# Scan of a hybrid layer: log decays from cumulative sums in DRAM and GpSimd differences, instead of TensorE products

## The chip, the cores and the metric

The kernel runs on one core of a Trainium2 chip. Its time is the device time of one execution in microseconds; the median of three runs before the change is 2723.74 us (2723.49 to 2727.6). Profile and trace come from one more execution.

## The reference

One layer (sequence 256, width 2048, batch 1): adaLN-modulated input, one combined input projection, a Mamba-2 SSD branch and a latent-attention branch, sigmoid gates, an output projection, a post-norm, then PEER retrieval and a second post-norm. The change is in the SSD scan, which for each of 64 heads (8 groups of 8) computes

```python
a_cs = jnp.cumsum(ad, axis=-1)                  # ad = dt * a, the log decays
decay = segsum_exp(ad)                          # exp(cs[l] - cs[s]) for s <= l, else 0
cb = jnp.einsum('bclgn,bcsgn->bgcls', cc, bc)
y_diag = jnp.einsum('bghcls,bcsghp->bclghp', cb[:, :, None] * decay, xdt)
```

plus the part that is carried over from earlier tokens. The kernel works with two blocks of 128 tokens instead of the reference's chunks of 64, which gives the same sums.

## The kernel before

The stages follow one another: setup, low-rank projections, attention, MLA output, SSD scan, gates, SSD output, mix, PEER. Each engine has its own instruction stream, in program order, and the streams meet at semaphores; nothing is reordered at run time.

Weights arrive in units of 1 MB through SP's queue into four `raw` buffers. For each unit ScalarE makes the rounded high part `whi` (`hi`, L1167), VectorE the rest `wlo` (`lo`, L1602), and TensorE multiplies: `channel_unit` (48 products of 256 columns, L725 to L731) or `token_unit` (24 of 512 columns, L700 to L706). `whi` of a unit may start once TensorE has finished the unit two before it.

The SSD stage has eight groups. In each, TensorE runs ten units: 0 to 3 for the group's x channels, 4 and 5 for B and C, 6 to 9 for z. After unit 2 it turns the previous group's y (L995). After unit 6 it turns x, after unit 7 it makes the three cb products, after unit 9 the y products (L986, L988), which end with `y_done`. VectorE, in this order: adaLN accumulation of quarter 0 (`ada2`, L1651), wlo of unit 4, quarter 1, wlo of unit 5, the convolution of x (L1923, L1930), wlo of unit 6, the convolution of B, wlo of 7, that of C, wlo of 8 and 9, then the mask and scaling of the decays (L1955), quarters 2 and 3, and the y epilogue.

The decays: GpSimd multiplies the upper triangle by the log decays of four heads (`rad`, L2327, 128x512, two buffers). TensorE's product with the strict triangle (L943) gives the differences in PSUM, two pieces after unit 2 and two after unit 3. ScalarE takes the exponential of each piece into `mt` (L1361): two pieces, then whi of unit 5, two pieces, then whi of unit 6. GpSimd also issues the loads of `w_ada` for the adaLN rows (L2299), two DMAs of 512 KB for a quarter, each of which waits until VectorE has read the buffer two DMAs earlier; and it scales x by dt, by the decay to the block's end and by D (L2336, L2339, L2342), once x is turned.

Of the kernel before, what the change touches and what calls it, by code (L numbers as in the profile page):

```python
# [8 lines left out]
F32 = mybir.dt.float32  # L9
# [4 lines left out]
ALU = mybir.AluOpType  # L14
# [120 lines left out]
def build(nc, a, out, stop="all"):  # L135
    ctx = ExitStack()
    with ctx:
        KB = 1024

        def at(name, offset, shape, dt=F32):  # L140
            return nc.alloc_sbuf_tensor_at(name, shape, dt, offset=SBUF_START + int(offset))
# [10 lines left out]
        def sem(name):  # L152
            return ctx.enter_context(nc.semaphore(name))
# [102 lines left out]
        rad = at("rad", 182 * KB, [P, 2, 4, P])  # L256
# [212 lines left out]
        rad_ready = sem("rad_ready")  # L469
        cb_done = sem("cb_done")  # L470
        cb_read = sem("cb_read")
        diff_done = sem("diff_done")
# [77 lines left out]
        ada_rows = nc.dram_tensor("ada_rows", (1, ADA_ALL * W), F32, kind="Internal").ap()  # L550
        x1_kept = nc.dram_tensor("x1_kept", (SEQ, D), F32, kind="Internal").ap()
# [125 lines left out]
        def _(pe):  # L677
# [67 lines left out]
            pe.sem_inc(diff_done, 2)  # L745
# [167 lines left out]
            if on("mla"):  # L913

                pe.wait_ge(adt_ready, 1)
                pe.wait_ge(o_read, 4)
                mm(aux[:, 2, 0:HEADS], strict, adt[:, 0, :], start=True, stop=True)
                mm(aux[:, 2, HEADS:2 * HEADS], upper, adt[:, 1, :], start=True, stop=True).then_inc(cum_ready, 1)
                pe.wait_ge(row_ready, ADA_MLA + 1)
                for s in range(4):  # L920
                    for q in range(4):

                        pe.wait_ge(o_split, q + 1)
                        token_unit(U_MLA, 4 * s + q, 0, 0, oT_hi, oT_lo, 4 * q, DC - 1, block_tiles(1 - s % 2))
                        if s and q == 0:
                            if s > 1:
                                pe.wait_ge(row_ready, ADA_MLA + s)
                            sum_slab(aux[:, 0, :], (s - 1) % 2, ADA_MLA + s - 1)
                pe.wait_ge(row_ready, ADA_MLA + 4)
                sum_slab(aux[:, 0, :], 1, ADA_MLA + 3)  # L930
            if on("ssd"):
                def ssd_pair(i, first):
                    for g in range(2):
# [3 lines left out]
                        def log_decays(ks):  # L937

                            for k in ks:
                                pe.wait_ge(rad_ready, grp * 4 + (k + 1))  # L940
                                if k >= 2:
                                    pe.wait_ge(decay_exp, grp * 4 + (k - 1))
                                mm(aux[:, 3 - k % 2, :], strict, rad[:, k % 2, :, :].rearrange("p h l -> p (h l)"),  # L943
                                   start=True, stop=True).then_inc(diff_done, 1)

                        for q in range(4):
                            channel_unit(U_SSD, u + q, i, N_SSD, h_hi, h_lo, 4 * q, DC - 1, slab_tiles(bx))
                            if q == 0 and grp:

                                sum_slab(aux[:, 2, :], 1 - g, grp - 1 + ADA_SSD)  # L950
                            if q == 2:

                                pe.wait_ge(row_ready, grp + (ADA_SSD + 1))
                                if not (first and g == 0):
                                    turn_y(grp)
                                log_decays((0, 1))
                            if q == 3:
                                log_decays((2, 3))
# [16 lines left out]
                        pe.wait_ge(decay_exp, grp * 4 + 4)  # L975
# [183 lines left out]
        def _(act):  # L1159
# [168 lines left out]
            if on("mla"):  # L1328
# [5 lines left out]
                F(fromst[:, :], aux[:, 2, HEADS:2 * HEADS], ACT.Exp).then_inc(decay_ready, 1)  # L1334
# [17 lines left out]
            if on("ssd"):  # L1352
                def ssd_pair(i, first):
                    for g in range(2):
# [3 lines left out]
                        def decays(ks):  # L1358
                            for k in ks:
                                act.wait_ge(diff_done, grp * 4 + (k + 3))  # L1360
                                F(mt[:, k // 2, 4 * (k % 2):4 * (k % 2) + 4, :].rearrange("p h l -> p (h l)"),  # L1361
                                  aux[:, 3 - k % 2, :], ACT.Exp).then_inc(decay_exp, 1)
# [230 lines left out]
        def _(dve):  # L1593
# [308 lines left out]
            if on("ssd"):  # L1902

                SSD_STEPS = 25 + DC - 1

                def ssd_pair(i, first):
                    for g in range(2):
# [42 lines left out]
                        V.tensor_copy(cbm[:, 2, :], aux[:, 2, 2 * P:3 * P]).then_inc(cb_read, 1)  # L1950
# [11 lines left out]
                        dve.wait_ge(y_done, grp + 1)  # L1962
# [322 lines left out]
        def _(pool):  # L2285
# [23 lines left out]
            if on("ssd"):  # L2309
# [6 lines left out]
                with pool.Fori(0, 4) as i:  # L2316
                    S.enter(i, 4)
                    for g in range(2):
# [3 lines left out]

                        for k in range(4):
                            if k == 2:
                                ada2(grp + ADA_SSD, 1, True)
                            pool.wait_ge(diff_done, grp * 4 + (k + 1))
                            G.tensor_tensor(rad[:, k % 2, :, :], upper.unsqueeze(1).broadcast_to([P, 4, P]),  # L2327
                                            adt[:, k // 2, ds(hd + 4 * (k % 2), 4)].unsqueeze(2).broadcast_to([P, 4, P]),
                                            ALU.mult).then_inc(rad_ready, 1)
# [17 lines left out]
                S.leave(4)  # L2347
# [133 lines left out]
```

## Time and profile before

| | |
|---|---|
| median of 3 runs | 2723.74 us |
| profiled execution, device time | 2723.15 us |
| its span in the trace | 2721.5 us |
| TensorE busy | 2358.4 us (87%) |
| VectorE busy | 2066.6 us (76%) |
| ScalarE busy | 1004.1 us (37%) |
| GpSimd busy | 886.4 us (33%) |
| chain that ended last, by engine | TensorE 60%, VectorE 26%, issue 5%, ScalarE 4%, DMA 4%, GpSimd 1% |

Busy times are sums over the span; an engine can be full in one stage and idle in another, so the stage in question has to be read by itself. A row of the windows view does that: after the stretch and its length it gives busy us (and instructions) of PE (TensorE), PEld (its weight loads), DVE (VectorE), ACT (ScalarE) and POOL (GpSimd), then TensorE's granted clock as a share of full speed, the busy share of the DMA engines and GB/s. The chain is followed back from the last instruction, at each step to what released it or to the instruction before it on its engine.

### The profile page before, as it was taken

Reading aid. Unit: us, or ns where it says so; the run is one execution under the profiler, and the core shown is the slowest. Engines: PE = TensorE matmul, PEld = TensorE weight load, DVE = VectorE, ACT = ScalarE, POOL = GpSimd, SP = SyncE. Lnnn points to the kernel's source line nnn. Section 1 sums busy time; section 2 is a strip of 40 time slices with the busy share of each in tenths; the row PEclk is TensorE's granted clock in tenths of the full one; section 3 lists DMA queues with packets and bytes.
Section 4 is the critical chain, followed back from the end, with each engine's and each line's share of the span. In section 5 each row is a group of like instructions: output and inputs, shape, how many; then the busy total and the mean of one; then the engine's idle time right before and its main releaser. Section 6 shows DMA issues by size and latency. Waiting matters only on the chain.

```text
span 2721.5 us, 34294 instructions
## 1 busy us (share of the span) xinstructions
PE 2358.4 (87%) x12516; PEld 1882.4 (69%) x12516; DVE 2066.6 (76%) x2519; ACT 1004.1 (37%) x1412; POOL 886.4 (33%) x745
## 2 busy tenths in 40 slices
PE   4799999999999999999969767666666699999994
PEld 3688877888888887888869766656656664444441
DVE  7777789788888786554576899999999786665577
ACT  2255443344444444433343223227776750000000
POOL 0000011222222220000001566656666654444354
PEclk9799999999999999999989887787787799999997
DMA  9767679566666665555745999999999879999996
GB/s 386 290 223 248 226 247 343 208 214 212 216 217 217 217 213 181 210 189 191 281 157 210 352 413 419 420 406 387 407 405 402 335 277 413 414 413 414 414 412 252
DMA packets 144869, 819.88 MB, mean 301 GB/s; under 512 B 16680, under 2 KB 19360, under 8 KB 70480
## 3 DMA queue, kind: packets, MB, share of 16 engines
q0 software_dynamic: 93200, 477.21, 44.8%
q1 hardware_dynamic: 48480, 335.95, 33.2%
q10 hardware_dynamic: 3040, 4.68, 0.5%
q8 instruction: 99, 1.62, 0.2%
q14 instruction: 50, 0.41, 0.0%
HBM read 813.55 MB, written 4.23 MB: 300 GB/s over the span
## 4 chain that ended last, share of the span: by engine, by line
PE 60%; DVE 26%; issue 5%; ACT 4%; DMA 4%; POOL 1%; ACTq 0%; DVEq 0%; POOLq 0%
PE aux L1148 15%; DVE rrow L2176 11%; PE ps L700 8%; PE ps L701 7%; PE ps L706 7%; PE ps L725 4%; PE ps L726 4%; PE ps L731 4%; DVE rrow_first L2176 2%; DVE acc L1651 2%; DMA ada_in<-in_p_ada 1%; DVE wlo L1602 1%; DVE ada_acc L1671 1%; PE aux L986 1%; DMA vden<-in_p_vd 1%
## 5 line engine op out<-in xcount | busy, mean ns | idle before, releaser
L1602 DVE TENSOR_TENSOR wlo<-raw,whi 128x2048 fp32r<-128x2048 f32 x216 | 499.6, 2314 | 296.0 <-ACT whi L1167 285.5
L1167 ACT ACTIVATE whi<-raw 128x2048 fp32r<-128x2048 f32 x216 | 412.1, 1910 | 660.1 <-PE ps L706 385.8
L2206 DVE SCALAR_TENSOR_TENSOR ps<-vrow,acc,ps 128x1024 f32<-128x1024 f32 x235 | 302.7, 1288 | 176.6 <-DMA vrow<-in_p_vg,acc 160.6
L2385 POOL DMA_INDIRECT rrow<-in_peer_u,acc x222 | 361.0, 1626 | 221.2 <-DVE dots L2176 116.3
L2176 DVE CUSTOM_DVE_ANT_0 rrow<-rrow,h 128x2048 f32<-128x2048 f32 x175 | 390.9, 2288 | 6.7 <-DMA rrow<-in_peer_u,acc 6.2
L2385 POOL DMA_INDIRECT vrow<-in_p_vg,acc x256 | 250.2, 978 | 255.2 <-DVE ps L2206 184.9
L1090 PE MATMUL aux<-hT,rT 128*128 128x128 f32 x1792 | 237.8, 296 | 66.0 <-ACT rT L1496 65.8
L2299 POOL DMA_DIRECT2D ada_in<-in_p_ada x128 | 69.3, 542 | 667.5 <-DVEq L1758 527.0
L1090 PEld LDWEIGHTS aux<-hT,rT 128*128 128x128 f32 x1792 | 230.3, 212 | 75.4 <-issue 59.6
L725 PE MATMUL ps<-h_hi,whi 128*128 128x256 f32 x1040 | 264.1, 294 | 0.1
L700 PE MATMUL ps<-whi,h_hi 128*128 128x512 f32 x576 | 234.2, 407 | 27.6 <-ACT whi L1167 26.8
L726 PE MATMUL ps<-h_lo,whi 128*128 128x256 f32 x1040 | 253.5, 284 | 0.0
L1148 PE MATMUL aux<-vden,wt 128*128 128x512 f32 x512 | 240.6, 592 | 0.0
L701 PE MATMUL ps<-whi,h_lo 128*128 128x512 f32 x576 | 229.3, 398 | 0.0
L1651 DVE SCALAR_TENSOR_TENSOR acc<-ada_in,csil,acc 128x512 f32<-128x512 f32 x240 | 184.8, 770 | 34.3 <-DMA ada_in<-in_p_ada 22.1
L725 PEld LDWEIGHTS ps<-h_hi,whi 128*128 128x128 f32 x1040 | 200.3, 193 | 12.9 <-issue 12.4
L726 PEld LDWEIGHTS ps<-h_lo,whi 128*128 128x128 f32 x1040 | 200.5, 193 | 5.5 <-issue 5.5
L1182 ACT ACTIVATE st<-st,con 128x2 f32<-128x2 f32 (+1 forms) x18 | 5.2, 294 | 507.5 <-DVE st L1629 507.2
L1148 PEld LDWEIGHTS aux<-vden,wt 128*128 128x128 f32 x512 | 97.4, 190 | 122.9 <-issue 122.9
L1496 ACT ACTIVATE rT<-ps 128x1024 f32<-128x1024 f32 x112 | 110.7, 1021 | 176.4 <-PE ps L1080 173.6
L1080 PE MATMUL ps<-con,rrow 128*128 128x128 f32 x752 | 131.4, 349 | 46.4 <-DMA rrow<-in_peer_u,acc 46.2
L1112 PE MATMUL aux<-oh 128*128 128x128 f32 x512 | 85.7, 328 | 93.4 <-ACT oh L1542 89.5
(357 smaller groups left out, 4300.7 us busy)
## 6 DMA issues: line engine op xcount, KB each, us to landing
raw<-in_p_in SPq DMA_DIRECT2D x104, 1024.0 KB, 4.9
ada_in<-in_p_ada POOLq DMA_DIRECT2D x128, 512.0 KB, 5.0
vden<-in_p_vd SPq DMA_DIRECT2D x64, 1024.0 KB, 8.0
ada_in<-in_p_ada SPq DMA_DIRECT2D x32, 1024.0 KB, 9.3
raw<-in_p_so SPq DMA_DIRECT2D x32, 1024.0 KB, 4.7
raw<-in_p_mo SPq DMA_DIRECT2D x16, 1024.0 KB, 7.1
raw<-in_p_bc SPq DMA_DIRECT2D x16, 1024.0 KB, 6.2
raw<-in_p_mix SPq DMA_DIRECT2D x16, 1024.0 KB, 4.8
```

The source lines that it names most:

```text
L700: mm(outs[b], x_hi[:, k, t], hi[:, kc, 0:width], start=(k == 0), stop=False)
L701: mm(outs[b], x_lo[:, k, t], hi[:, kc, 0:width], start=False, stop=False)
L725: mm(o, wh, x_hi[:, k, :], start=(k == 0 and first), stop=False, skip_group_check=True)
L726: mm(o, wh, x_lo[:, k, :], start=False, stop=False, skip_group_check=True)
L1090: last = mm(aux[:, 3, j * P:j * P + P], rT[:, kc, :], hT[b][:, kc, :], start=(kc == 0), stop=(kc == DC - 1), skip_group_check=True)
L1148: last = mm(aux[:, 2 * b + n, :], wt_column(b, 2 * u + q), vden[:, u % 4, q, n * W:n * W + W], start=(u == 0 and q == 0), stop=(u == NVU - ...
L1167: F(whi[:, n % 2, :, 0:cols_], raw[:, n % 4, :, 0:cols_], ACT.Copy).then_inc(hi_ready, 1)
L1602: V.tensor_tensor(wlo[:, n % 2, :, 0:cols_], raw[:, n % 4, :, 0:cols_], whi[:, n % 2, :, 0:cols_].bitcast(F32), ALU.subtract).then_inc(lo_ ...
L1651: last = V.scalar_tensor_tensor(acc_, tile[:, kc, :], csil[:, k:k + 1], acc_, ALU.mult, ALU.add)
L2176: last = V.tensor_tensor_reduce(row, row, h2[:, b, :], 1.0, 0.0, ALU.mult, ALU.add, dots[:, k, e:e + 1])
L2206: last = V.scalar_tensor_tensor(o, row, w, o, ALU.mult, ALU.add)
L2385: return G.indirect_dma_start(out=dst, out_offset=None, in_=table, in_offset=bass.IndirectOffsetOnAxis(ap=eid_all[:, r:r + 1], axis=0))
```

## The change

In the MLA stage TensorE makes four more small products behind the two that were there: the cumulative sums of both blocks, with tokens in the partitions (into `cs`, which takes over the tile of `sin2`) and with heads in the partitions (into `csT`). ScalarE copies both out of PSUM and stores `csT` to a DRAM tensor `cs_rows`, one row of 128 for each block and head. In each group GpSimd then broadcasts the eight rows of each block to all partitions, straight into `mt`, and subtracts the column `cs` from each head's 128x128 piece, clamped to at most 0. ScalarE's exponential works in place. `rad` and TensorE's difference products are gone. The broadcasts write `mt`, so they wait for the previous group's `y_done`. GpSimd's loop over group pairs is written out.

```diff
                 mm(aux[:, 2, 0:HEADS], strict, adt[:, 0, :], start=True, stop=True)
-                mm(aux[:, 2, HEADS:2 * HEADS], upper, adt[:, 1, :], start=True, stop=True).then_inc(cum_ready, 1)
+                mm(aux[:, 2, HEADS:2 * HEADS], upper, adt[:, 1, :], start=True, stop=True)
+                for b in range(BLK):
+                    mm(aux[:, 3, b * HEADS:(b + 1) * HEADS], upper, adt[:, b, :], start=True, stop=True)
+                    last = mm(aux[0:HEADS, 1, b * P:b * P + P], adt[:, b, :], upper, start=True, stop=True)
+                last.then_inc(cum_ready, 1)
...
-                        def log_decays(ks):
-
-                            for k in ks:
-                                pe.wait_ge(rad_ready, grp * 4 + (k + 1))
-                                if k >= 2:
-                                    pe.wait_ge(decay_exp, grp * 4 + (k - 1))
-                                mm(aux[:, 3 - k % 2, :], strict, rad[:, k % 2, :, :].rearrange("p h l -> p (h l)"),
-                                   start=True, stop=True).then_inc(diff_done, 1)
-
...
-                                log_decays((0, 1))
-                            if q == 3:
-                                log_decays((2, 3))
...
-                        pe.wait_ge(decay_exp, grp * 4 + 4)
...
-                F(fromst[:, :], aux[:, 2, HEADS:2 * HEADS], ACT.Exp).then_inc(decay_ready, 1)
+                F(fromst[:, :], aux[:, 2, HEADS:2 * HEADS], ACT.Exp)
+                F(cs[:, :, :].rearrange("p b h -> p (b h)"), aux[:, 3, 0:BLK * HEADS], ACT.Copy)
+                F(csT[:, :, :].rearrange("h b l -> h (b l)"), aux[0:HEADS, 1, 0:BLK * P], ACT.Copy).then_inc(decay_ready, 1)
+                act.wait_ge(decay_ready, 1)
+                for b in range(BLK):
+                    nc.scalar.dma_start(cs_rows[b * HEADS:(b + 1) * HEADS, :], csT[:, b, :]).then_inc(cs_kept, 16)
...
-                                act.wait_ge(diff_done, grp * 4 + (k + 3))
-                                F(mt[:, k // 2, 4 * (k % 2):4 * (k % 2) + 4, :].rearrange("p h l -> p (h l)"),
-                                  aux[:, 3 - k % 2, :], ACT.Exp).then_inc(decay_exp, 1)
+                                act.wait_ge(diff_ready, grp * 4 + (k + 1))
+                                m = mt[:, k // 2, 4 * (k % 2):4 * (k % 2) + 4, :].rearrange("p h l -> p (h l)")
+                                F(m, m, ACT.Exp).then_inc(decay_exp, 1)
...
-                with pool.Fori(0, 4) as i:
-                    S.enter(i, 4)
+                pool.wait_ge(cs_kept, 16 * BLK)
+                for i in range(4):
                     for g in range(2):
                         grp = i * 2 + g
                         ada2(grp + ADA_SSD, 0, True)
                         hd = i * 2 * HG + g * HG
 
+                        pool.wait_ge(y_done, grp + 1)
+                        for b in range(BLK):
+                            G.dma_start(mt[:, b].rearrange("p h l -> p (h l)"),
+                                        cs_rows.rearrange("(b h) l -> b (h l)", b=BLK)[b:b + 1, ds(hd * P, HG * P)]
+                                        .broadcast_to([P, HG * P])).then_inc(cs_in, 16)
+                        ada2(grp + ADA_SSD, 1, True)
+                        pool.wait_ge(cs_in, grp * 32 + 32)
                         for k in range(4):
-                            if k == 2:
-                                ada2(grp + ADA_SSD, 1, True)
-                            pool.wait_ge(diff_done, grp * 4 + (k + 1))
-                            G.tensor_tensor(rad[:, k % 2, :, :], upper.unsqueeze(1).broadcast_to([P, 4, P]),
-                                            adt[:, k // 2, ds(hd + 4 * (k % 2), 4)].unsqueeze(2).broadcast_to([P, 4, P]),
-                                            ALU.mult).then_inc(rad_ready, 1)
+                            for h in range(4 * (k % 2), 4 * (k % 2) + 4):
+                                m = mt[:, k // 2, h, :]
+                                last = G.tensor_scalar(m, m, cs[:, k // 2, hd + h:hd + h + 1], 0.0, ALU.subtract, ALU.min)
+                            last.then_inc(diff_ready, 1)
                         ada2(grp + ADA_SSD, 2, True)
```

On VectorE the copy of `cbm` is now counted among its own steps (`SSD_STEPS` 26 for 25), and its wait for `y_done` is one higher, since TensorE adds one at its start.

## Rows read from the trace of the kernel before

**Rows 1.** Windows, one a group: busy us, instructions by engine, clock, DMA, GB/s.

```profile
687.00:755.00 68.00, 67.44 (x448) 59.99 (x446) 55.11 (x64) 31.86 (x33) 19.90 (x17) 1.00 0.61 208
...
sum 550.00, PE 545.15 PEld 485.69 DVE 438.99 ACT 249.22 POOL 154.89; mean PE 68.14 PEld 60.71 DVE 54.87 ACT 31.15 POOL 19.36
```

**Rows 2.** Tile rad: ns min/median/max, first and last start us.

```profile
L943 PE MATMUL aux<-rad,con x64: 590/592/595, 497.4 to 988.0; 128*128 128x512 f32 x64
L2327 POOL TENSOR_TENSOR rad<-con,adt x32: 1029/1514/2519, 479.7 to 984.4; 128x512 f32<-128x512 f32 x32
```

**Rows 3.** Chain that ended last, one group: start us, us, what.

```profile
703.71 1.72 PE aux L943 x4
...
724.40 0.29 PE ps L700
...
751.38 0.91 PE aux L988 x2
```

**Rows 4.** TensorE's waits in the scan stage: total us, times, longest.

```profile
PE aux L995 <- DVE yg L1980: 4.0, 7, 0.6
PE ps L700 <- DVE wlo L1602: 0.8, 1, 0.8
```

**Rows 5.** VectorE's timeline, one group: start us, us, what, idle before.

```profile
705.61 2.29 DVE L1602 TENSOR_TENSOR wlo<-raw,whi 128x2048 fp32r<-128x2048 f32 x1 [0.23 <-DVE acc L1651]
708.50 3.99 DVE L1651 SCALAR_TENSOR_TENSOR acc<-ada_in,csil,acc 128x512 f32<-128x512 f32 x4 [0.59 <-DMA ada_in<-in_p_ada]
713.15 2.29 DVE L1602 TENSOR_TENSOR wlo<-raw,whi 128x2048 fp32r<-128x2048 f32 x1 [0.67 <-ACT whi L1167]
...
721.86 2.28 DVE L1602 TENSOR_TENSOR wlo<-raw,whi 128x2048 fp32r<-128x2048 f32 x1
...
738.25 3.15 DVE L1602 TENSOR_TENSOR wlo<-raw,whi 128x2048 fp32r<-128x2048 f32 x1 [2.10 <-ACT whi L1167]
```

**Rows 6.** ScalarE's timeline, the same group.

```profile
706.84 1.09 ACT L1361 ACTIVATE mt<-aux 128x512 f32<-128x512 f32 x2
711.21 1.91 ACT L1167 ACTIVATE whi<-raw 128x2048 fp32r<-128x2048 f32 x1 [3.28 <-PE ps L731]
```

**Rows 7.** Line L1651 in the scan stage: ns min/median/max.

```profile
L1651 DVE SCALAR_TENSOR_TENSOR acc<-ada_in,csil,acc x120: 734/752/1414, 496.6 to 1029.7; 128x512 f32<-128x512 f32 x120
```

**Rows 8.** Line L2381, GpSimd, ns min/median/max; one of three tiles.

```profile
L2381 POOL TENSOR_SCALAR keysT<-con,acc x10: 602/625/2766, 2146.0 to 2677.5; 128x128 f32<-128x128 f32 x10
```

**Rows 9.** GpSimd's groups by shape: busy us, mean ns, idle before.

```profile
L2372 POOL TENSOR_SCALAR adabc<-adabc 128x2048 f32<-128x2048 f32 x1 | 5.4, 5391 | 20.1 <-DMA adabc<-ada_rows 20.1
```

**Rows 10.** GpSimd's timeline, the same group and the next load.

```profile
706.09 0.53 POOL L2299 DMA_DIRECT2D ada_in<-in_p_ada  x1 [1.08 <-DVEq L1758]
706.63 3.62 POOL L2327 TENSOR_TENSOR rad<-con,adt 128x512 f32<-128x512 f32 x2
...
738.21 1.05 POOL L2339 TENSOR_TENSOR xend<-xdt,toend 128x512 f32<-128x512 f32 x1 [0.16 <-POOL xdt L2336]
...
756.81 0.53 POOL L2299 DMA_DIRECT2D ada_in<-in_p_ada  x1 [2.40 <-DVEq L1758]
```

**Rows 11.** DMA issues: count, KB each, median us to landing.

```profile
adabc<-ada_rows POOLq DMA_DIRECT2D x3, 1024.0 KB, 16.1
```

**Rows 12.** Chain, start of the MLA output.

```profile
377.48 0.66 PE aux L917 x2
...
378.56 1.21 issue
```

**Rows 13.** ScalarE's timeline, start of the MLA output.

```profile
387.35 1.92 ACT L1167 ACTIVATE whi<-raw 128x2048 fp32r<-128x2048 f32 x1 [4.44 <-PE ps L706]
```

**Rows 14.** TensorE's timeline, end of the MLA output.

```profile
477.64 1.02 PE L801 MATMUL aux<-acc,con 128*1 128x512 f32 x2 [3.73 <-DVE acc L1651]
```

**Rows 15.** Windows around that gap, columns as in rows 1.

```profile
470.00:475.00 5.00, 3.91 (x18) 2.90 (x16) 4.67 (x5) 1.48 (x2) 0.00 (x0) 1.00 0.88 287
...
480.00:485.00 5.00, 5.00 (x35) 5.00 (x34) 1.72 (x3) 0.00 (x0) 1.83 (x2) 0.74 0.97 326
```

More of the change, by code:

```diff
@@ L255, in build @@
         yg = at("yg", 178 * KB, [P, BLK, W])
-        rad = at("rad", 182 * KB, [P, 2, 4, P])
+        csT = at("csT", 142 * KB, [HEADS, BLK, P])
+        cs = sin2
         mt = at("mt", 186 * KB, [P, BLK, HG, P])
@@ L468, in build @@
         xskip_ready = sem("xskip_ready")
-        rad_ready = sem("rad_ready")
+        cs_in = sem("cs_in")
+        diff_ready = sem("diff_ready")
         cb_done = sem("cb_done")
-        cb_read = sem("cb_read")
-        diff_done = sem("diff_done")
+        cs_kept = sem("cs_kept")
         decay_exp = sem("decay_exp")
@@ L550, in build @@
         ada_rows = nc.dram_tensor("ada_rows", (1, ADA_ALL * W), F32, kind="Internal").ap()
+        cs_rows = nc.dram_tensor("cs_rows", (BLK * HEADS, P), F32, kind="Internal").ap()
         x1_kept = nc.dram_tensor("x1_kept", (SEQ, D), F32, kind="Internal").ap()
@@ L744, in _ @@
             pe.sem_inc(pe_used, 2)
-            pe.sem_inc(diff_done, 2)
+            pe.sem_inc(y_done, 1)
             pe.sem_inc(acc_summed, 2)
@@ L1902, in _ @@
             if on("ssd"):
-                SSD_STEPS = 25 + DC - 1
+                SSD_STEPS = 26 + DC - 1
                 def ssd_pair(i, first):
@@ L1949, in ssd_pair @@
                                                upper.unsqueeze(1).broadcast_to([P, 2, P]), ALU.mult))
-                        V.tensor_copy(cbm[:, 2, :], aux[:, 2, 2 * P:3 * P]).then_inc(cb_read, 1)
+                        S.step(V.tensor_copy(cbm[:, 2, :], aux[:, 2, 2 * P:3 * P]))
                         S.wait()
@@ L1960, in ssd_pair @@
                         lo(U_SSD, u + 11, i, N_SSD)
-                        dve.wait_ge(y_done, grp + 1)
+                        dve.wait_ge(y_done, grp + 2)
                         dve.wait_ge(xskip_ready, grp + 1)
@@ L2346, in _ @@
                         ada2(grp + ADA_SSD, 3, True)
-                S.leave(4)
             if on("mix"):
```

## The prediction, made before the result was known

> **What bounds the kernel now.** I read the page first (busy shares, the chain), then the stretch that the change touches, then one group of it instruction by instruction. The scan stage runs from about 480 to 1030 us as eight nearly equal groups, 68.6 us each. In its windows TensorE is busy 545.15 of 550 us at a granted clock of 1.00, VectorE 438.99, ScalarE 249.22, GpSimd 154.89 [rows 1]. So TensorE looks like the bound, and the log-decay products are on its stream: 64 records of 592 ns, two for each of the 32 products [rows 2]; two products and what surrounds them take 1.72 us of the chain, twice in a group [rows 3].
>
> But a chain that runs along one full engine does not say how close the next engine is. TensorE's list of waits in the stage holds only two entries, 4.0 us for the turn of y and one wait of 0.8 us for wlo [rows 4], while VectorE finishes the wlo of the group's unit 6 at 721.86 + 2.28 = 724.14 [rows 5] and TensorE starts that unit at 724.40 [rows 3]. VectorE is 0.26 us from being the bound there. What stands before that wlo on VectorE, in its order: wlo of unit 4, four accumulation steps of the adaLN row, wlo of unit 5 (which began after 0.67 us of waiting for ScalarE's whi), the convolution from 715.44 to 721.86 (6.42 us), wlo of unit 6 [rows 5].
>
> **The parts of the change.**
>
> *Removed from TensorE:* 16 pairs of 1.72 us [rows 3], 27.5 us of its stream, if nothing else were near. VectorE limits the use of it: with the pair gone, unit 3 ends 1.72 us earlier, ScalarE's whi of unit 5 could begin at 711.21 - 1.72 = 709.5 [rows 6], and VectorE could begin its wlo as soon as the four accumulation steps are done; those run from 708.50 [rows 5] and need 0.752 us each by the median [rows 7], so with their gaps to 711.7. Then 711.7 + 2.29 + 6.42 + 2.28 = 722.7, and unit 6 starts near 723.0: 1.4 us gained in a group, 11 us in all, not 27.5, even with decays that cost nothing.
>
> *Removed from GpSimd:* four rad products in a group, median 1.514 us, shortest 1.029 [rows 2].
>
> *Added to GpSimd:* two broadcasts of 512 KB and sixteen subtract-and-clamp instructions of 128x128 in a group. The nearest row is its multiply by a column of a 128x128 tile, shortest 602 ns, median 625 [rows 8]; the same kind at 128x2048 took 5391 [rows 9]. Low end: the rad product's shortest rate, 1029/512 = 2.0 ns an element, 0.26 us. High end: the second operation costs a second pass, 1.24 us. I take 0.62, the same instruction in shape and operand kinds but for the second operation.
>
> At one place the Trainium skill would have it otherwise. Its page "GPSIMD Engine Reference", section 3.1, gives a best case of some 1.8 cycles an element at 1.2 GHz, an estimate of 0.19 us for 128 elements, and with it the sum would go the way of the second rival below. The rows here say 2.5 ns an element and about 0.3 us fixed (5391 for 2048, 625 for 128), so the measurement is kept.
>
> *When they can start.* The broadcasts wait for the previous group's y (products end 751.38 + 0.91 = 752.29 [rows 3]), but in GpSimd's order they stand behind the adaLN load of quarter 0, which issues its second half at 756.81 [rows 10], so the new wait costs nothing. Behind them comes the load of quarter 1, which waits for VectorE to have read quarter 0; it ends at 706.09 + 0.53 = 706.62, and the rad product starts at 706.63 now [rows 10]. That is 18 us after the broadcasts' issue, at 757.3 less the 68.6 of a group. The nearest broadcasts of a DRAM row took 16.1 us for 1 MB [rows 11], the bytes of both new ones together. So they have landed, barely at this price and easily at a smaller one. The sixteen start at 706.63.
>
> *What they collide with.* The two engines take turns: when wlo (two SBUF inputs) ran from 705.61 to 707.90, the rad pair issued at 706.63 needed 3.62 us instead of 2.06, and when GpSimd's xend was first at 738.21, it kept 1.05 and the wlo begun at 738.25 needed 3.15 instead of 2.29 [rows 2, 5, 10]. So my sum makes each wait for the other's whole instruction. Of 0.62 us I let 0.5 exclude the other engine (an estimate: the rest is start-up).
>
> [...]
>
> *The sum for one group,* in the times of rows 5, 6 and 10. The first of the sixteen is held to 707.9 and ends at 708.4, the second at 709.0; then four alternate with VectorE's four accumulation steps, 0.5 + 0.76 each: 714.0; two more alone: 715.3. That is the eighth, and only then may ScalarE do the second of its first two exponentials. They stand in its queue ahead of whi of unit 5, which now starts at 711.21 after 3.28 us of idling [rows 6]. So the slack is there, and it is spent: exponential 0.6 (715.9), whi 1.91 (717.8), wlo 2.29 and one GpSimd instruction of 0.5 (720.6), convolution 6.42 (727.0), wlo 2.28 (729.3), unit 6 at 729.6 instead of 724.40: 5.2 us late. Of the last eight, four end by 717.8, one goes ahead of wlo and three behind it: 722.5; exponential and whi of unit 6 follow to 725.0, under the convolution, at no cost. After unit 6 nothing has changed until the next group, so the delay is kept. TensorE's shorter stream helps nothing: it only waits longer, about 5 us ahead of unit 5. Eight groups at 5.2 give 41.6 us.
>
> *Ahead of the scan:* four small products join the two in front of the MLA output (the first of these takes 0.66 us), where TensorE has 1.21 us of room until its first unit [rows 12]; at half of 0.66 to 0.66 each, 1.3 to 2.6 together, they overrun by 0.1 to 1.4 us, on the chain: I take 1.0, nearer to the row. ScalarE's two copies and two stores fall into its 4.44 us of idling [rows 13]. Without that cover they would cost about 1 us.
>
> *Nothing:* the second wait on the copy of cbm, the loop written out on GpSimd, exponentials that read SBUF instead of PSUM (the same 128x512), the semaphore changes. Removed with the products is also the wait of the cb product on the last exponential, which lies two units behind the start of unit 6.
>
> Sum, against the profiled execution (2723.15 us, 2721.5 of span and 1.65 around it; the median is 2723.74): 2723.15 + 41.6 + 1.0 = 2765.75, 2766 us.
>
> **The rivals.**
>
> 1. *Late but not in each other's way.* If instructions this short don't exclude VectorE, the eighth ends at 706.63 + 8 x 0.62 = 711.6, unit 6 starts at 725.4, 1.0 us late: 2723.15 + 8 + 1 = 2732. Against it: the two collisions above. For it: the 128x128 rows were mostly not held up. Chance 0.13.
>
> 2. *Faster.* GpSimd keeps up. VectorE's wlo of unit 5 starts as it does now, at 713.15, if the eighth instruction ends by 710.6 (exponential 0.6, whi 1.91): 4.0 us for eight, 0.5 each with collisions; from there down to 0.32 each it gains, until VectorE's 1.4 us a group are won: 2723.15 - 11 + 1 = 2713; with VectorE not limiting, all of TensorE's 27.5 us: 2697. The rows say 0.62 without collisions [rows 8]. Chance 0.10.
>
> 3. *The clamp doubles the instruction.* At 1.24 us the sixteenth decides: eighth at 720.2, sixteenth near 732.4, then exponential, whi and wlo of unit 6 (0.6 + 1.9 + 2.3): unit 6 at 737.5, 13.1 us late: 2723 + 105 + 1 = 2829; at 0.8 us about 2778. Chance 0.15, mostly at the smaller price.
>
> 4. *The clock.* TensorE idled 3.73 us ahead of 477.64 [rows 14]; the granted clock was 1.00 (2.4 GHz) in the five microseconds before and 0.74, partly the 1.2 GHz level, from 480 to 485 [rows 15]. The new 5 us of waiting ahead of unit 5 would do this in every group. As it stands, unit 6 waits for VectorE anyway, so a slower unit 5 is hidden. If the fall comes behind unit 6's start, about 1.3 us (0.26 of 5) are lost in each: +10, 2776. Chance 0.09.
>
> 5. *Broadcasts late.* If each of the two takes 16.1 us, one after the other, they land 15 us too late: 8 x 15 on top, 2886. Chance 0.03.
>
> **How the numbers follow.** The forecast has 0.50. The rivals sum to 0.50. A run of this kernel can tell 0.2%, 5.4 us. Faster: rival 2, 0.10. Within 0.2%: the lower half of rival 1, near 0.55 us an instruction, 0.06. Slower: the rest, 0.84. The range reaches down to rival 1 (2730) and up past the clock and the dearer instruction (2800); outside are rival 2, the doubled instruction and the late broadcasts, some 0.2.
>
> **What would show it.** In the changed profile: sixteen GpSimd instructions of 128x128 in a group near 0.62 us where VectorE idles and 1.2 where it accumulates; ScalarE's exponentials waiting for GpSimd, the second ending near 9 us after the quarter 1 load; whi of unit 5 then idle on them and not on TensorE; TensorE waits of about 5 us ahead of unit 5 and 2 to 3 us ahead of unit 6, by wlo; a group of about 73.8 us. I am wrong if the group stays at 68.6 or falls, if the 128x128 instruction is under 0.5 or over 0.8 us, or if exponentials wait for a DMA.

## The result, and the profile after

The changed kernel takes 2752.15 us (2748.59 to 2755.42, 6 runs) against 2725.67 us (2721.97 to 2733.47, 6 runs) for the kernel before on the same chip: a ratio of 1.0092, 95% interval [1.0079, 1.0105]. That is 26 us slower. The forecast was 2766, its range 2730 to 2800. The direction and the mechanism held; the size was some 14 us too large.

The profiled execution took 2753.6 us, its span 2751.9 us, 30.4 more than before. From the end of one group's y products (its y end, for short) to the next it is now 72.34 us (506.4 us over seven groups) instead of 68.81 (481.7 over seven). The windows view of one group, columns as in [rows 1]:

```profile
696.00:768.00 72.00, 65.99 (x442) 60.37 (x441) 53.88 (x65) 32.05 (x33) 29.91 (x31) 0.98 0.61 217
```

TensorE is busy 65.99 of 72 us, where it was busy 67.44 of 68 [rows 1]. It has lost work and gained more idle time than it lost. The view of tile mt, columns as in [rows 2], gives the new instruction: 0.71 us where nothing holds it up, 2.70 at most.

```profile
L2331 POOL TENSOR_SCALAR mt<-mt,sin x128: 702/710/2702, 501.7 to 1023.1; 128x128 f32<-128x128 f32 x128
L1360 ACT ACTIVATE mt<-mt x32: 629/631/637, 506.8 to 1023.8; 128x512 f32<-128x512 f32 x32
```

The waits of the scan stage, which answer to [rows 4] (us in total, times, longest): TensorE now waits in all eight groups ahead of unit 5 (L727) and in six of them ahead of unit 6 (L702), each time for wlo; ScalarE waits for GpSimd ahead of the exponentials.

```profile
ACT mt L1360 <- POOL mt L2331: 91.3, 32, 5.5
PE ps L727 <- DVE wlo L1600: 32.0, 8, 4.3
PE ps L702 <- DVE wlo L1600: 5.5, 6, 1.3
```

One group on four engines (start us, us, engine and what, idle time before and its releaser). GpSimd:

```profile
718.13 0.53 POOL L2297 DMA_DIRECT2D ada_in<-in_p_ada  x1 [1.17 <-DVEq L1756]
718.69 15.79 POOL L2331 TENSOR_SCALAR mt<-mt,sin 128x128 f32<-128x128 f32 x16
```

ScalarE, VectorE and TensorE beside it:

```profile
723.56 0.63 ACT L1360 ACTIVATE mt<-mt 128x512 f32<-128x512 f32 x1 [4.33 <-POOL mt L2331]
727.01 0.63 ACT L1360 ACTIVATE mt<-mt 128x512 f32<-128x512 f32 x1 [2.81 <-POOL mt L2331]
727.60 1.91 ACT L1160 ACTIVATE whi<-raw 128x2048 fp32r<-128x2048 f32 x1
```

```profile
718.01 2.29 DVE L1600 TENSOR_TENSOR wlo<-raw,whi 128x2048 fp32r<-128x2048 f32 x1 [0.23 <-DVE acc L1649]
720.72 1.54 DVE L1649 SCALAR_TENSOR_TENSOR acc<-ada_in,csil,acc 128x512 f32<-128x512 f32 x2 [0.42 <-DMA ada_in<-in_p_ada]
723.47 1.55 DVE L1649 SCALAR_TENSOR_TENSOR acc<-ada_in,csil,acc 128x512 f32<-128x512 f32 x2 [1.21 <-DMA ada_in<-in_p_ada]
729.54 2.29 DVE L1600 TENSOR_TENSOR wlo<-raw,whi 128x2048 fp32r<-128x2048 f32 x1 [4.52 <-ACT whi L1160]
...
738.23 2.28 DVE L1600 TENSOR_TENSOR wlo<-raw,whi 128x2048 fp32r<-128x2048 f32 x1
```

```profile
731.89 0.39 PE L727 MATMUL ps<-h_hi,whi 128*128 128x256 f32 x1 [4.26 <-DVE wlo L1600]
740.57 0.50 PE L702 MATMUL ps<-whi,h_hi 128*128 128x512 f32 x1 [1.19 <-DVE wlo L1600]
```

The load of quarter 1 is issued by 718.66, and only then do the sixteen start. The eighth ends 8.3 us later, the second exponential at 727.64, whi of unit 5 begins at 727.60, not on TensorE's release as in [rows 6] but behind the exponential. VectorE has stood idle for 4.52 us when it comes. The chain of waits runs along these same instructions (start us, us, what):

```profile
718.13 0.53 POOL ada_in L2297
718.69 8.29 POOL mt L2331 x8
...
727.60 1.92 ACT whi L1160
...
738.32 2.21 DVE wlo L1600
740.57 0.50 PE ps L702
```

Where the 30 us went, by TensorE's timeline: 0.7 us were there before the changed part began (378.13 against 377.48 at the first small product), 1.0 came with the four products, 3.7 in the first group and 24.7 in the seven after it. Behind the scan the two kernels differ by 0.4 us.

### The profile page after: what moved, and what is told of

Its sections match the earlier page's. It is cut to its first block, busy times and chain, and to the rows that moved or that the text cites. A ratio compares the mean times of both kernels' runs of the same rounds, so it can differ in the third digit from the quotient of the medians.

```text
span 2751.9 us, 33961 instructions
## 1 busy us (share of the span) xinstructions
PE 2344.2 (85%) x12460; PEld 1880.7 (68%) x12460; DVE 2054.3 (75%) x2519; ACT 1006.0 (37%) x1414; POOL 963.4 (35%) x857
## 4 chain that ended last, share of the span: by engine, by line
PE 53%; DVE 29%; issue 5%; ACT 4%; DMA 4%; POOL 3%; DVEq 0%; ACTq 0%; POOLq 0%
PE aux L1141 15%; DVE rrow L2174 12%; PE ps L702 8%; PE ps L703 7%; PE ps L708 7%; PE ps L727 3%; PE ps L733 3%; PE ps L728 3%; POOL mt L2331 2%; DVE acc L1649 2%; DVE rrow_first L2174 2%; DVE wlo L1600 2%; ACT whi L1160 1%; DVE ada_acc L1669 1%; PE aux L979 1%
## 5 line engine op out<-in xcount | busy, mean ns | idle before, releaser
L727 PE MATMUL ps<-h_hi,whi 128*128 128x256 f32 x1040 | 273.5, 300 | 33.3 <-DVE wlo L1600 32.0
L728 PE MATMUL ps<-h_lo,whi 128*128 128x256 f32 x1040 | 267.1, 294 | 0.0
L702 PE MATMUL ps<-whi,h_hi 128*128 128x512 f32 x576 | 234.7, 407 | 32.6 <-ACT whi L1160 26.9
L727 PEld LDWEIGHTS ps<-h_hi,whi 128*128 128x128 f32 x1040 | 211.7, 204 | 44.1 <-DVE wlo L1600 33.6
L728 PEld LDWEIGHTS ps<-h_lo,whi 128*128 128x128 f32 x1040 | 211.9, 204 | 1.7 <-issue 1.7
```

Source lines behind the costliest of these rows:

```text
L702: mm(outs[b], x_hi[:, k, t], hi[:, kc, 0:width], start=(k == 0), stop=False)
L727: mm(o, wh, x_hi[:, k, :], start=(k == 0 and first), stop=False, skip_group_check=True)
L728: mm(o, wh, x_lo[:, k, :], start=False, stop=False, skip_group_check=True)
```

## The experiments

Theory A (lateness): in ScalarE's order the exponentials stand ahead of whi of units 5 and 6, so GpSimd's first eight subtractions, which start only behind the quarter-1 load, set when wlo5 (wlo of unit 5; the other units likewise), the convolution, wlo6 and unit 6 come. Theory B: the sixteen cost by themselves, by holding up VectorE. Theory C: TensorE is the bound, and its 27.5 us come back as soon as the delay is gone. All times are medians; ratios are to the kernel before in the same batch; "group" is the mean from y end to y end over seven groups of the profiled execution, whose own time stands beside it.

| run | us | ratio [95%] | profiled us | group us |
|---|---|---|---|---|
| before | 2722.8 to 2726.7 by batch | | 2723.15 | 68.81 |
| changed | 2752.15 | 1.0092 [1.0079, 1.0105] | 2753.60 | 72.34 |
| no subtractions | 2723.16 | 0.9985 [0.9971, 0.9999] | 2730.39 | 68.73 |
| eight ahead of the load | 2736.73 | 1.0030 [1.0016, 1.0045] | 2740.98 | 70.89 |
| one operation | 2747.59 | 1.0069 [1.0044, 1.0093] | 2749.78 | 71.68 |
| differences on ScalarE | 2722.90 | 0.9987 [0.9972, 1.0003] | 2728.33 | 68.39 |
| exponentials behind whi | 2723.89 | 0.9998 [0.9986, 1.0011] | 2723.14 | 68.44 |
| early quarter 0 | 2715.49 | 0.9968 [0.9954, 0.9981] | 2710.93 | 67.25 |
| each subtraction twice | 2846.82 | 1.0446 [1.0419, 1.0472] | 2850.09 | 84.31 |
| before with early quarter 0 | 2725.56 | 1.0003 [0.9988, 1.0018] | 2722.20 | 68.85 |
| both edits | 2710.32 | 0.9950 [0.9933, 0.9968] | 2710.05 | 67.25 |
| ScalarE, early quarter 0 | 2716.29 | 0.9976 [0.9965, 0.9986] | 2715.04 | 68.23 |

**No subtractions.** GpSimd only broadcasts and frees ScalarE behind the quarter-1 load; ScalarE takes the exponentials of the broadcast sums themselves.

```diff
-                        for k in range(4):
-                            for h in range(4 * (k % 2), 4 * (k % 2) + 4):
...
-                            last.then_inc(diff_ready, 1)
+                        pool.sem_inc(diff_ready, 4)
```

> The changed kernel without GpSimd's sixteen subtractions (left out: the decays are exponentials of the broadcast sums); ScalarE is released where GpSimd would start them, behind the load of quarter 1. Theory A, the loss is lateness (the eighth subtraction ends 8.3 us after that load and two exponentials stand ahead of whi of unit 5), and what is left is bounded by VectorE's own order, 1.4 us a group: about 2713, ratio to before 0.996. Theory C, TensorE was the bound and its 27.5 us come free once nothing is late: about 2697, 0.990. Clock drops ahead of unit 5 should be gone, the group near 67.2 us (A) or 65.2 us (C).

Measured 2723.16 us: the subtractions are worth 29 us, the whole loss. But against the kernel before it gains 0.01 to 0.29%, though TensorE's products are gone as well. Theory C falls: of the 27.5 us that TensorE saved, 19.6 go into waiting ahead of unit 6 (waits in the scan stage). Theory A's own figure, 2713, missed as well, by 10 us; part of the rest goes to TensorE's clock, which the last experiment shows.

```profile
PE ps L702 <- DVE wlo L1600: 19.6, 8, 2.7
```

**Eight ahead of the load.** The first eight subtractions before the quarter-1 load, the others behind it.

```diff
-                        ada2(grp + ADA_SSD, 1, True)
                         pool.wait_ge(cs_in, grp * 32 + 32)
                         for k in range(4):
+                            if k == 2:
+                                ada2(grp + ADA_SSD, 1, True)
```

> The changed kernel with the first eight subtractions ahead of the load of quarter 1 instead of behind it; same instructions. Theory A, lateness: the broadcasts land 7 us after their issue, some 10 us ahead of that load, so eight subtractions (5.7 us and some collisions) end before it and the exponentials are on time: 2713 to 2718, ratio 0.996 to 0.998. Theory B, sixteen subtractions slow VectorE through SBUF wherever they stand: 2742 or more, 1.007.

Measured 2736.73 us, between the two expectations: some two thirds of the loss cured by the ratios (1.0030 of 1.0092). Groups are between 67.9 and 75.6 us long. GpSimd and VectorE in the longest:

```profile
703.29 10.55 POOL L2332 TENSOR_SCALAR mt<-mt,sin 128x128 f32<-128x128 f32 x8 [10.34 <-DMA mt<-cs_rows]
713.79 1.12 POOL L2297 DMA_DIRECT2D ada_in<-in_p_ada  x2
```

```profile
721.20 3.22 DVE L1649 SCALAR_TENSOR_TENSOR acc<-ada_in,csil,acc 128x512 f32<-128x512 f32 x4 [8.63 <-DMA ada_in<-in_p_ada]
```

The lateness has moved: the eight first wait for the broadcasts, are then held up beside VectorE's instructions (10.55 us instead of 8 x 0.71 = 5.7), and the load behind them reaches VectorE 8.63 us late. In GpSimd's one stream, whichever of the two went second was late.

**One operation.** The minimum alone; the subtraction is left out.

```diff
-    last = G.tensor_scalar(m, m, cs[:, k // 2, hd + h:hd + h + 1], 0.0, ALU.subtract, ALU.min)
+    last = G.tensor_scalar(m, m, cs[:, k // 2, hd + h:hd + h + 1], None, ALU.min)
```

> The changed kernel with one operation (minimum) in each of the sixteen instructions, the subtraction left out. If the second operation is what lifted them from 0.62 to 0.71 us, they fall to 0.62, the eighth ends 0.7 us earlier, 8 x 0.7 = 6 us in all: 2746, ratio 1.007. If operations are free: 2752, 1.009, still 0.71 us each.

```profile
L2331 POOL TENSOR_SCALAR mt<-mt,sin x128: 588/596/2479, 505.3 to 1020.4; 128x128 f32<-128x128 f32 x128
```

The second operation costs 0.710 - 0.596 = 0.11 us: no second pass. The eighth ends 0.67 us earlier behind the load (7.33 against 8.00 us, means of seven groups), and a group is 0.67 us shorter: the end of the eighth passes in full into the group. The total falls by 4.6 us, though the two intervals overlap.

**Differences on ScalarE.** A Relu with a bias column takes difference and clamp, with the sign turned; the exponential has scale -1; the first eight Relus stand ahead of whi of unit 4.

```diff
+    last = F(m, m, ACT.Relu, bias=cs[:, k // 2, ds(i * 2 * HG + (g * HG + h), 1)], scale=-1.0)
...
-    F(m, m, ACT.Exp).then_inc(decay_exp, 1)
+    F(m, m, ACT.Exp, scale=-1.0).then_inc(decay_exp, 1)
```

> The changed kernel with the differences on ScalarE: relu(cs - broadcast) with a column as bias, sixteen of 128x128, eight of them ahead of whi of unit 4, then exp of the negative; GpSimd only issues the broadcasts. ScalarE's added 16 x 0.25 us fit into its idling. Theory A: as the run without subtractions, 2713 to 2718, 0.996 to 0.998. Theory C: about 2697, 0.990. If ScalarE's order becomes the new delay (whi of unit 4 or 5 later than now): 2724 or more.

```profile
L1366 ACT ACTIVATE mt<-mt,sin x128: 382/387/402, 499.5 to 994.6; 128x128 f32<-128x128 f32 x128
```

ScalarE needs 0.39 us for what GpSimd does in 0.71, and is never held up (402 ns at most). Eight of them take 2.45 us one behind the other, 0.31 each, not the 0.25 expected. The time is that of the kernel without subtractions, within 0.3 us, and like it above theory A's 2713 to 2718.

**Exponentials behind whi.** GpSimd unchanged; on ScalarE each pair of exponentials moves one step back.

```diff
-                        decays((0, 1))
                         ada2_bias(grp + ADA_SSD)
                         hi(U_SSD, u + 5, i, N_SSD)
-                        decays((2, 3))
+                        decays((0, 1))
                         hi(U_SSD, u + 6, i, N_SSD)
+                        decays((2, 3))
```

> The changed kernel with one thing moved: on ScalarE the first two exponentials of a group stand behind whi of unit 5 instead of ahead of it, the last two behind whi of unit 6. GpSimd does the same sixteen subtractions at the same place. Theory A (lateness through ScalarE's order): whi5 no longer waits for GpSimd, so wlo5, the convolution and wlo6 come when they came without the subtractions, and the exponentials, needed only 22 us later by VectorE's product with cbm, are late for nobody. Expected group 68 to 69.5 us instead of 72.3 and a total of 2718 to 2730 us (the kernel without subtractions took 2723). Theory B (GpSimd's sixteen instructions cost by themselves, holding up VectorE or the memory they share while they run): they still run beside the convolution, the group stays near 72 us and the total at 2745 to 2752.

Measured 2723.89 us. Two calls moved by one place take back 28 us (26 by the ratios), with the same sixteen subtractions in the same place of GpSimd's order. Here the eighth even ends later, 9.8 us after the load in the group below against 8.3, since it now meets wlo5. That decides for theory A against B. ScalarE and VectorE in one group:

```profile
711.79 1.92 ACT L1160 ACTIVATE whi<-raw 128x2048 fp32r<-128x2048 f32 x1 [3.97 <-PE ps L733]
...
718.34 0.63 ACT L1360 ACTIVATE mt<-mt 128x512 f32<-128x512 f32 x1 [2.68 <-POOL mt L2331]
718.88 1.90 ACT L1160 ACTIVATE whi<-raw 128x2048 fp32r<-128x2048 f32 x1
```

```profile
712.85 1.67 DVE L1649 SCALAR_TENSOR_TENSOR acc<-ada_in,csil,acc 128x512 f32<-128x512 f32 x2 [0.59 <-DMA ada_in<-in_p_ada]
714.75 2.29 DVE L1600 TENSOR_TENSOR wlo<-raw,whi 128x2048 fp32r<-128x2048 f32 x1 [0.23 <-DVE acc L1649]
```

whi5 is released by TensorE again and done at 713.71; wlo5 now follows VectorE's own accumulations. The second exponential still ends late, at 718.97, but wlo5 no longer waits for it.

**Early quarter 0.** ScalarE's order as in the changed kernel. VectorE accumulates quarter 0 of the next group in its idle time ahead of wlo of unit 13, so that the quarter-1 loads and the subtractions behind them start earlier. VectorE's loop over the pairs is written out for that.

```diff
-                        ada2(slab, 0, True, g)
                         lo(U_SSD, u + 4, i, N_SSD)
...
+                        if grp < 7:
+                            ada2(slab + 1, 0, True, 1 - g)
                         lo(U_SSD, u + 13, i, N_SSD)
```

> The changed kernel with ScalarE's order as it is, but VectorE accumulates quarter 0 of the next group's adaLN slab in its 3.4 us of idle time ahead of wlo of unit 13 instead of at the head of the next group; its loop over the pairs is written out for that. GpSimd's quarter-1 loads are thereby issued some 7 us earlier, and the subtractions behind them start some 7 us earlier. Theory A (the start, tied to the quarter-1 load, makes the lateness): the 8th subtraction ends before whi5 wants ScalarE, the 3.8 us of lateness goes and VectorE's 3 us are taken out of its bound stretch too: 66 to 69 us a group, total 2700 to 2728. Theory B (the duration of the subtractions costs wherever they stand): group 71 to 72, total 2742 to 2752.

Measured 2715.49 us, 37 us under the changed kernel (34 by the ratios) and faster than the kernel before. The subtractions are no faster (median 712 ns, and the sixteen take 17.3 us in most groups instead of 15.3 to 15.8), but they start 7.5 us sooner after the y end. The edit does two things: it cures the lateness, and it takes four accumulations out of VectorE's work ahead of wlo5. So the 37 us are not the start's alone; with the lateness already cured by ScalarE's order, the edit still takes off 13 us (both edits, below). A last 3.7 us of lateness, in one group, is left in TensorE's waits, because the first group has no group ahead of it:

```profile
PE ps L727 <- DVE wlo L1600: 3.7, 1, 3.7
```

**Each subtraction twice.** Ahead of each, one of the same form into a tile that nothing reads.

```diff
+    S.step(G.tensor_scalar(spare[:, h, :], upper, cs[:, k // 2, hd + h:hd + h + 1], 0.0,
+                           ALU.subtract, ALU.min))
     last = G.tensor_scalar(m, m, cs[:, k // 2, hd + h:hd + h + 1], 0.0, ALU.subtract, ALU.min)
```

> The changed kernel with each subtraction done twice on GpSimd: sixteen more instructions of the same shape and kind in a group, each ahead of the real one, writing to a tile that nothing reads. By theory A every us that the 8th real subtraction ends later is a us of the group, since wlo5 already waits for it: it ends 0.71 x 8 to 8.3 us later, so 5.7 to 8.3 us a group, 46 to 66 us in all: 2798 to 2818. If instead part of GpSimd's time were hidden (a cover that the 3.8 us a group do not yet use up, or that ScalarE's second pair is the one that counts), it would be under 35 us, below 2787.

Measured 2846.82 us, 94.7 more than the changed kernel, above both expectations. I had counted the first link alone. ScalarE, the second pair of one group (line numbers one higher; L1161 is whi, here of unit 6):

```profile
697.14 0.63 ACT L1361 ACTIVATE mt<-mt 128x512 f32<-128x512 f32 x1 [4.90 <-POOL mt L2336]
697.68 1.89 ACT L1161 ACTIVATE whi<-raw 128x2048 fp32r<-128x2048 f32 x1
```

```profile
699.60 2.29 DVE L1601 TENSOR_TENSOR wlo<-raw,whi 128x2048 fp32r<-128x2048 f32 x1 [4.20 <-ACT whi L1161]
```

The second pair holds whi6 up too, and wlo6, which follows the convolution directly in the changed kernel, waits 4.20 us for it. TensorE then waits ahead of unit 6, 4.3 to 5.1 us in the seven groups, and behind this wait its granted clock is below 1.00 (windows, columns as in [rows 1]; unit 6 starts at 701.95):

```profile
702.00:707.00 5.00, 5.00 (x15) 4.03 (x16) 4.45 (x6) 2.02 (x2) 0.00 (x0) 0.68 0.59 210
```

The group grew by 11.96 us. By the means of the seven groups, the eighth subtraction ends 5.4 us later, just under the 5.7 to 8.3 expected of this link; the wait for whi6 gives 4.3; and unit 6, which takes 7.3 to 8.6 us instead of 5.75, gives 2.3.

**Before with early quarter 0.** The same edit on the kernel before.

> The kernel before with the same early accumulation of quarter 0 as in the run on the early start, as its control. In the kernel before GpSimd's work waits for TensorE's products and not for the quarter-1 load alone, and TensorE waited for VectorE only 5.5 us in all and VectorE for TensorE little, so both are near their bound: an estimate of 0 to 10 us gained, 2714 to 2727. If it gains as much as the changed kernel gains by it (over 20 us), the early start cures no lateness of the change but shortens a chain that both have.

Measured 2725.56, ratio 1.0003 [0.9988, 1.0018]: nothing. In the kernel before, TensorE has no idle time for it to fill. So the gain of the early start belongs to the changed kernel.

**Both edits.** Early quarter 0 and the exponentials behind whi together.

> The changed kernel with both edits that cured it: the early accumulation of quarter 0 on VectorE and the exponentials behind whi of units 5 and 6 on ScalarE. In the trace of the early start alone whi5 still stood behind the second exponential (ended 709.83, whi5 begun 710.35, with 0.53 us of waiting put down to TensorE), and TensorE waited 12.5 us in all for VectorE ahead of its token units. If the exponentials still hold whi5 up, the order takes up to 0.5 us a group off, 0 to 4 us: 2711 to 2716 against 2715.5. If VectorE's own work from wlo5 through the convolution to wlo6 is the bound by now, nothing is left to gain: 2715 to 2718.

Measured 2710.32 us, ratio 0.9950 [0.9933, 0.9968], the lowest median, just under the first expectation; its interval overlaps that of early quarter 0 alone. Its steady groups are as long as there, 67.25 us; what the order adds is the first group, 68.2 us from the row product ahead of the scan (L803) to its y end instead of 72.0. What bounds it is seen in ScalarE's, VectorE's and TensorE's timelines of one group:

```profile
707.88 1.91 ACT L1160 ACTIVATE whi<-raw 128x2048 fp32r<-128x2048 f32 x1 [3.98 <-PE ps L733]
```

```profile
709.83 2.41 DVE L1600 TENSOR_TENSOR wlo<-raw,whi 128x2048 fp32r<-128x2048 f32 x1 [2.04 <-ACT whi L1160]
...
718.65 2.28 DVE L1600 TENSOR_TENSOR wlo<-raw,whi 128x2048 fp32r<-128x2048 f32 x1
```

```profile
705.76 2.08 PE L733 MATMUL ps<-h_hi,wlo 128*128 128x256 f32 x16
...
720.98 0.51 PE L702 MATMUL ps<-whi,h_hi 128*128 128x512 f32 x1 [1.62 <-DVE wlo L1600]
```

Unit 3 ends at 707.84, releases whi5, then wlo5, the convolution, wlo6 and unit 6: 13.1 us, as before the change (711.21 to 724.40 [rows 3, 6], 13.2). The pair of products that stood ahead of unit 3's end came back: from y end to the end of unit 3 it is 26.0 us (681.87 to 707.84) instead of 27.5 (683.69 to 711.21). The pair behind it ran beside this chain; without it TensorE waits 1.62 us ahead of unit 6 instead.

**ScalarE, early quarter 0.**

> The kernel with the differences on ScalarE (a Relu with a bias column, then the exponential with scale -1; GpSimd only broadcasts) with the early accumulation of quarter 0 on VectorE added. It took 2722.9 without it, limited by VectorE ahead of unit 6. If the 12 us gained by the early accumulation in the changed kernel over its reordered form come from taking 3 us a group out of VectorE's chain, it gains the same here: 2708 to 2716. If the two times eight Relus (2.45 us each) now hold whi4 and whi6 up on ScalarE, less: 2716 to 2724.

Measured 2716.29 us, at the low edge of the second case's range: 6.6 less than without the early start (3 by the ratios, whose intervals overlap). Groups are 67.0 to 67.3 us long, or 68.9 to 69.3, and TensorE's clock makes the difference. Here is the start of unit 6 in a long group, which began at 651.76 after a wait of 1.91 us, and in a short one, at 789.53 after 1.88 (windows, columns as in [rows 1]):

```profile
652.00:657.00 5.00, 5.00 (x16) 3.92 (x16) 4.82 (x8) 0.00 (x0) 0.00 (x0) 0.66 0.62 210
790.00:795.00 5.00, 5.00 (x24) 4.08 (x23) 4.86 (x7) 0.00 (x0) 0.00 (x0) 1.00 0.70 220
```

At 0.66, partly the 1.2 GHz level, unit 6 took 7.37 us, at 1.00 (2.4 GHz) 5.78. The traces of no subtractions, differences on ScalarE and exponentials behind whi show the same: in three of the seven groups of each, unit 6 takes 7.1 to 8.6 us behind its wait. Without these groups their means are 67.7 to 67.9 us instead of 68.4 to 68.7, and this run's is 67.2. In which groups the clock falls stays open: with the exponentials behind whi it stayed at 1.00 after a wait of 2.60 us and fell after one of 2.03.

## Why the prediction was right, and where it was off

*The bound.* That VectorE stood 0.26 us behind TensorE at unit 6 decided the case. The bound on the gain, 1.4 us a group instead of 3.4, was nearly right where it was worked out for. With the accumulations at their old place (no subtractions, differences on ScalarE, exponentials behind whi) their loads come a little too late for it, and the groups in which the clock stayed up are 0.9 to 1.2 us shorter. Over all groups only 0.1 to 0.4 us are left, because in three of seven the clock fell behind the wait ahead of unit 6. That is the clock rival's second case, at 1.3 to 2.8 us each, in kernels that it was not forecast for. The version with both edits reaches 68.81 - 67.25 = 1.6, but with the accumulations moved, and there the chain from unit 3 through ScalarE ends last: that this is close to 1.4 is partly luck.

*The instruction.* 0.62 us taken, 0.71 measured. The column multiply [rows 8] was the right row; the second operation costs 0.11 us. By the Trainium skill's best case ("GPSIMD Engine Reference", section 3.1) an estimate of 0.19 us had stood beside it; at that rate eight would end in time. The trace differs, and the measurement decides.

*The start.* Sixteen behind the quarter-1 load, broadcasts landed long before (issued at 699.49, 7.1 us to landing by the median, used from 718.69): as forecast. In the run that put eight subtractions directly behind them, GpSimd waited 10.34 us for them in one group; so much of the 18 us of cover was needed.

*The collisions.* This term was mis-sized, and its direction was wrong for VectorE. The sum let each engine wait for the other: four subtractions alternating with four accumulations, and 0.5 us of waiting ahead of wlo5. In the trace VectorE waits for nothing: its pairs of accumulations take 1.54 and 1.55 us, wlo5 2.29, as when it is alone. In this kernel GpSimd alone pays. Here are its first instruction, beside a wlo, two that meet no VectorE instruction but the tail of an accumulation, and two of which the second meets wlo5:

```profile
718.69 2.19 POOL L2331 TENSOR_SCALAR mt<-mt,sin 128x128 f32<-128x128 f32 x1
...
724.71 1.58 POOL L2331 TENSOR_SCALAR mt<-mt,sin 128x128 f32<-128x128 f32 x2
...
729.02 3.39 POOL L2331 TENSOR_SCALAR mt<-mt,sin 128x128 f32<-128x128 f32 x2
```

All sixteen take 15.79 us where 16 x 0.71 = 11.4 would do: 4.4 us of waiting on GpSimd. Up to the eighth, the instruction was taken 0.7 us too cheap and the collisions 1.1 us too dear; that these nearly cancel is luck. So the eighth ended 8.3 us after the load, against 8.7 forecast, and unit 6 started 21.9 us after it (718.66 to 740.57), against 23.0: a miss of 1.1 us a group, 0.5 of it wlo5's wait and 0.4 the eighth's end.

*What I had left out.* 0.4 us a group at the other end. The quarter-1 load is issued by 22.56 us after the y end (696.10 to 718.66) instead of 22.93 (683.69 to 706.62 [rows 10]). VectorE does not make this difference: its wlo behind the y sums waits for ScalarE in both kernels, and the accumulations that free the load's buffer end 21.7 us after the y end in both. Before:

```profile
698.32 2.29 DVE L1602 TENSOR_TENSOR wlo<-raw,whi 128x2048 fp32r<-128x2048 f32 x1 [2.29 <-ACT whi L1167]
...
703.84 1.54 DVE L1651 SCALAR_TENSOR_TENSOR acc<-ada_in,csil,acc 128x512 f32<-128x512 f32 x2 [0.15 <-DVE acc L1651]
```

and after:

```profile
710.72 2.29 DVE L1600 TENSOR_TENSOR wlo<-raw,whi 128x2048 fp32r<-128x2048 f32 x1 [3.38 <-ACT whi L1160]
...
716.24 1.54 DVE L1649 SCALAR_TENSOR_TENSOR acc<-ada_in,csil,acc 128x512 f32<-128x512 f32 x2 [0.15 <-DVE acc L1649]
```

GpSimd issues the load 0.71 us behind these accumulations before (705.38 to 706.09 [rows 10]) and 0.35 after (717.78 to 718.13). In the trace of the kernel before, register instructions of the rolled loop stand between the wait and the issue; with the loop written out they are gone. The prediction had put the written-out loop at nothing; no run changes the loop alone. With the 1.1 us above and these 0.4 us, 5.2 a group become 3.7; measured were 3.5, and the eight groups give 28.4 us by the trace, against 41.6 forecast.

*Ahead of the scan.* 1.0 us taken, 1.0 measured: the chain at the start of the MLA output has no "issue" left, where 1.21 us stood before [rows 12].

```profile
380.27 0.62 PE aux L922 x2
380.89 0.62 PE aux L923 x2
381.51 0.73 PE ps L702
```

*The rivals.* Late without collisions (2732) was wrong for another reason than I gave: VectorE was indeed not held up, but GpSimd was, and at 0.71 us. The doubled instruction fell (0.71, not 1.24). The clock did as forecast: after 4.26 us of idling the granted clock of the next stretch was 0.72, partly the 1.2 GHz level, with unit 5 inside it, and 1.00 (2.4 GHz) again in the one behind (windows, columns as in [rows 1]):

```profile
733.00:738.00 5.00, 5.00 (x33) 5.00 (x33) 5.00 (x14) 3.47 (x3) 2.54 (x5) 0.72 0.95 351
738.00:743.00 5.00, 3.81 (x23) 3.19 (x22) 4.57 (x7) 3.39 (x6) 0.00 (x0) 1.00 0.39 131
```

Unit 5 ran slower and unit 6 still waited 1.19 us for wlo6, so this was hidden; it is part of why that wait was 1.2 and not the 2 to 3 us that I had named. That sign missed, as did the 73.8 us of a group.

## What to carry to other kernels

Work taken from a full engine returns only as far as the next chain lets it, and the part of it that stands behind that chain's start returns nothing: find that start (here the end of unit 3) before you count. When a slower engine takes over a step, look not at its total but at what stands behind the step in the consumer's order; here moving two pairs of exponentials one place back was worth 28 us. A wait that seems to cost only its own length can cost more: where the clock fell behind it, the next unit took 1.3 to 2.9 us longer. An edit that fills idle time can be worth nothing alone and something only after another edit has made room for it (early quarter 0: 0 before the change, 37 after it, 13 after it with the order mended).

## What was unexpected of the hardware

In the changed kernel GpSimd and VectorE did not take turns. A 128x128 GpSimd instruction that met a wlo (two SBUF inputs, 2.29 us) took up to 2.70 us, while the wlo kept its 2.29; beside the convolution, which reads PSUM, it kept its 0.7 (the last three of the sixteen, GpSimd's timeline):

```profile
732.39 2.09 POOL L2331 TENSOR_SCALAR mt<-mt,sin 128x128 f32<-128x128 f32 x3
```

With early quarter 0, VectorE paid a little beside such instructions: 2.41 us for the wlo at 709.83 shown above. With 128x512 instructions in the kernel before, it paid more (3.15 us for a wlo [rows 5]).

The Trainium skill ("SBUF — State Buffer", section "Who interferes with whom") has VectorE and GpSimd contend for a shared pair of ports when a VectorE instruction has two SBUF inputs and the GpSimd instruction reads SBUF, and not when the VectorE instruction, outside its 2-port modes, has at most one. The trace agrees: beside wlo and beside accumulations GpSimd's instructions take up to 2.70 and 1.24 us instead of 0.71, beside the convolution 0.70. VectorE's side hardly shows it for the short instructions: the wlo at 729.54 began while one was in flight and still took 2.29 us. Spans on GpSimd are rough, so how its time divides into reading and start-up is not settled here.
